# Transposing normed tokens by DMA instead of on TensorE in a hybrid decoder layer

### What does this kernel compute?

```python
def rms_norm(x, w):
    xf = x.astype(jnp.float32)
    y = xf * lax.rsqrt(jnp.mean(xf * xf, axis=-1, keepdims=True) + EPS)
    return (y * w.astype(jnp.float32)).astype(x.dtype)
...
def swiglu_ffn(x, w_up, w_down):
    gate, up = jnp.split(x @ w_up, 2, axis=-1)
    return (jax.nn.silu(gate) * up) @ w_down
...
def decoder_layer(x, ...):
    x = x + 0.5 * rms_norm(swiglu_ffn(rms_norm(x, ffn1_norm_pre), ffn1_w_up, ffn1_w_down), ffn1_norm_post)
    m, nk, nv, nc, ns = parallel_mixers(rms_norm(x, mix_norm_pre), w_in, ...)
    x = x + rms_norm(m, mix_norm_post)
    x = x + 0.5 * rms_norm(swiglu_ffn(rms_norm(x, ffn2_norm_pre), ffn2_w_up, ffn2_w_down), ffn2_norm_post)
    return x, nk, nv, nc, ns
```

### What was edited?

From the fifth tile on in both FFNs, and for all 17 tiles in the mixer's norm, the 8 TensorE transposes and the eviction from PSUM go. SyncE issues one transposing DMA per tile from `hb` to `hT` (or `hbm` to `hTm`), and VectorE multiplies the norm weight into the destination in place, SBUF to SBUF. `hb` comes free when the transfer has landed. The first four tiles of each FFN keep the TensorE path. A transfer into `hT` waits until the present group's last up product has been read. TensorE's waits for the mixer's PSUM banks go with the transposes. SyncE stores `hTm` of a tile one slot later than before, behind the next tile's work. The hunks left out declare the new semaphores and drop unused ones.

```diff
...
@@ -566,7 +566,6 @@
 def pe_down_first(q, k, w):
 
     e, S = q.e, k.sig
-    nxt = next_tiles(FFN_GROUPS, 0)
 
     def products(i, hh, j0, j1):
         for j in range(j0, j1):
@@ -580,19 +579,9 @@
         for i in range(3):
             for hh in range(2):
                 products(i, hh, j0, j1)
-        for m in ((0, 1), (2,), (3,), ())[part]:
-            q.wait_ge(*S['hb'].at(w, nxt[m]))
-            if m < 2 and w == 2:
-                q.wait_ge(*S['post'].at(1, 15))
-            if m >= 2:
-                q.wait_ge(*S['hT'].at(w, nxt[m - 2]))
-            pe_transpose(q, k, w, nxt[m], 6 + m % 2, k.hb[:, nxt[m] % 2, :])
-    q.wait_ge(*S['hT'].at(w, nxt[2]))
+    if w == 2:
+        q.wait_ge(*S['post'].at(1, 15))
     products(3, 0, 0, 22)
-    if w == 0:
-        q.wait_ge(*S['post'].at(0, 0))
-        pe_mixer_transpose(q, k, 0, 0)
-    q.wait_ge(*S['hT'].at(w, nxt[3]))
     products(3, 1, 0, 22)
 
 
@@ -624,27 +613,11 @@
                 q.wait_ge(*S['actT'].at(w, gi, i - 3))
             elif gi == 1:
                 q.wait_ge(*S['post'].at(w, i))
-                if w == 0 and i in (0, 2):
-                    q.wait_ge(*S['hT'].at('m', i // 2))
-            elif i == 1 and w == 0 and gi > 0:
-                q.wait_ge(*S['hT'].at('m', n0 - 2))
             elif i == 2 and gi > 0:
                 q.wait_ge(*S['post'].at(w, last_in_banks_4_5(gi - 1)))
             elif i in (1, 2) and w == 2 and gi == 0:
                 q.wait_ge(*S['post'].at(1, 14 if i == 1 else 16))
             pe_up(q, k, w, gi, i)
-            if w == 0 and gi > 1 and i == 4:
-                q.wait_ge(*S['post'].at(w, n0 - 1))
-                pe_mixer_transpose(q, k, n0 - 1, 6)
-            elif w == 0 and gi == 1 and i == 0:
-                q.wait_ge(*S['post'].at(w, 2))
-                pe_mixer_transpose(q, k, 1, 4)
-            elif w == 0 and gi == 1 and i == 3:
-                q.wait_ge(*S['post'].at(w, 3))
-                pe_mixer_transpose(q, k, 2, 6)
-            elif w == 0 and gi == 1 and i == 7:
-                q.wait_ge(*S['hT'].at('m', 2))
-                pe_mixer_transpose(q, k, 3, 6)
         q.wait_ge(*S['actT'].at(w, gi, 21))
         if gi == 0:
             pe_down_first(q, k, w)
@@ -654,24 +627,13 @@
             b = 6 if i % 2 == 0 else 4
             if i >= 2:
                 q.wait_ge(*S['post'].at(w, n - 2))
-            elif i == 0 and w == 0:
-                q.wait_ge(*S['hT'].at('m', n - 1))
             elif i == 0:
                 q.wait_ge(*S['post'].at(w, n - 1))
-            nxt = next_tiles(FFN_GROUPS, gi)
             for hh in range(2):
                 for j in range(22):
                     x = e.matmul(bank(k, b + hh), lhsT=k.actT[:, j, i * 128:(i + 1) * 128], rhs=k.wdn[:, j, hh * 512:(hh + 1) * 512],
                                  start=(j == 0), stop=(j == 21))
                 x.then_inc(*S['out_mm'].by(w, n, hh))
-                if hh == 0 and i == 0:
-                    pe_norm_transposes(q, k, w, nxt[:2], nxt)
-                elif hh == 0:
-                    pe_norm_transposes(q, k, w, normed_in(FFN_GROUPS, gi, i - 1), nxt)
-            if w == 0 and i >= 1:
-                if i >= 2:
-                    q.wait_ge(*S['hT'].at('m', n - 2))
-                pe_mixer_transpose(q, k, n - 1, 2)
 
 
 def wblock(kind, c):
@@ -1048,11 +1010,9 @@
 def pe_mixer(q, k):
     S = k.sig
     q.wait_ge(*S['cf_in'].at())
-    q.wait_ge(*S['hT'].at('m', 15))
     for p in PLAN:
         if p[0] == 'mtr':
             q.wait_ge(*S['post'].at(0, 16))
-            pe_mixer_transpose(q, k, 16, 6)
         elif p[0] == 'D':
             step, d = p[1], p[2]
             if step == 'ck':
@@ -1464,7 +1424,7 @@
     e.reciprocal(out=k.rstd[:, s:s + 1], in_=k.rstd[:, s:s + 1]).then_inc(*S['recip'].by(w, n))
     q.wait_ge(*S['recip'].at(w, n))
     if n >= 2:
-        q.wait_ge(*S['tr'].at(w, n - 2))
+        q.wait_ge(*transposed(k, w, n - 2))
     e.tensor_scalar(out=k.hb[:, s, :], in0=norm_source(k, w, n)[:, s, :], scalar1=k.rstd[:, s:s + 1], scalar2=None,
                     op0=ALU.mult).then_inc(*S['hb'].by(w, n))
 
@@ -1474,6 +1434,27 @@
     q.wait_ge(*S['tr'].at(w, n))
     e.tensor_tensor(out=k.hT[:, :, place * 128:(place + 1) * 128], in0=bank16(k, bankno).rearrange("p (c n) -> p c n", n=128),
                     in1=bc(k.gpreT[:, w, :].unsqueeze(2), [128, 8, 128]), op=ALU.mult).then_inc(*S['hT'].by(w, n))
+
+
+def transposed(k, w, n):
+
+    return k.sig['tr'].at(w, n) if n < 4 else k.sig['hT_in%d' % (n % 2)].at(w, n)
+
+
+def dve_gain(q, k, w, n, place):
+
+    e, S = q.e, k.sig
+    q.wait_ge(*transposed(k, w, n))
+    x = k.hT[:, :, place * 128:(place + 1) * 128]
+    e.tensor_tensor(out=x, in0=x, in1=bc(k.gpreT[:, w, :].unsqueeze(2), [128, 8, 128]), op=ALU.mult).then_inc(*S['hT'].by(w, n))
+
+
+def dve_mixer_gain(q, k, n):
+
+    e, S = q.e, k.sig
+    q.wait_ge(*S['hTm_in%d' % (n % 2)].at(n))
+    x = k.hTm[:, n % 2, :].rearrange("p (c n) -> p c n", n=128)
+    e.tensor_tensor(out=x, in0=x, in1=bc(k.gpreT[:, 1, :].unsqueeze(2), [128, 8, 128]), op=ALU.mult).then_inc(*S['hT'].by('m', n))
 
 
 def dve_mixer_hb(q, k, n):
@@ -1482,7 +1463,7 @@
     e.reciprocal(out=k.mrstd[:, :], in_=k.mrstd[:, :]).then_inc(*S['recip'].by('m', n))
     q.wait_ge(*S['recip'].at('m', n))
     if n >= 1:
-        q.wait_ge(*S['tr'].at('m', n - 1))
+        q.wait_ge(*S['hTm_in%d' % ((n - 1) % 2)].at(n - 1))
     e.tensor_scalar(out=k.hbm[:, :], in0=k.Xr[:, n % 2, :], scalar1=k.mrstd[:, 0:1], scalar2=None,
                     op0=ALU.mult).then_inc(*S['hb'].by('m', n))
 
@@ -1518,17 +1499,18 @@
 
     nxt = next_tiles(FFN_GROUPS, 0)
     for m in range(2):
-        dve_evict(q, k, w, nxt[m], m, 6 + m)
+        dve_gain(q, k, w, nxt[m], m)
     for m in range(2, 4):
         dve_hb(q, k, w, nxt[m])
     for m in range(2, 4):
-        dve_evict(q, k, w, nxt[m], m, 4 + m)
+        dve_gain(q, k, w, nxt[m], m)
     for i in range(4):
-        if w == 0 and i >= 1:
+        dve_post(q, k, w, i, FIRST_DOWN[i])
+        if w == 0 and i == 0:
+            dve_mixer_hb(q, k, 0)
+        if w == 0 and i >= 2:
+            dve_mixer_gain(q, k, i - 2)
             dve_mixer_hb(q, k, i - 1)
-        dve_post(q, k, w, i, FIRST_DOWN[i])
-        if w == 0 and i in (1, 2):
-            dve_mixer_evict(q, k, i - 1, FIRST_DOWN[2 * i - 2])
 
 
 def dve_ffn(q, k, w):
@@ -1543,11 +1525,11 @@
             e.tensor_tensor(out=k.actT[:, j, 0:T], in0=bank(k, (i % 3) * 2 + 1, T), in1=k.sg[i % 2][:, 0:T],
                             op=ALU.mult).then_inc(*S['actT'].by(w, gi, i))
             if w == 0 and gi == 1 and i == 4:
-                dve_mixer_evict(q, k, 2, 6)
+                dve_mixer_gain(q, k, 2)
             if w == 0 and gi > 0 and i == (4 if gi == 1 else 2):
                 dve_mixer_hb(q, k, n0 - 1)
             if w == 0 and gi > 0 and i == (9 if gi == 1 else 6):
-                dve_mixer_evict(q, k, n0 - 1, 6)
+                dve_mixer_gain(q, k, n0 - 1)
             for m in norm_at(w, gi, i - 1):
                 dve_hb(q, k, w, m)
         if gi == 0:
@@ -1556,14 +1538,14 @@
         for i in range(nt):
             n = n0 + i
             for m in nxt[:2] if i == 0 else normed_in(FFN_GROUPS, gi, i - 1):
-                dve_evict(q, k, w, m, nxt.index(m), nxt.index(m) % 2)
+                dve_gain(q, k, w, m, nxt.index(m))
             for m in normed_in(FFN_GROUPS, gi, i):
                 dve_hb(q, k, w, m)
             if w == 0 and i >= 1:
                 dve_mixer_hb(q, k, n - 1)
             dve_post(q, k, w, n, 6 if i % 2 == 0 else 4)
             if w == 0 and i >= 1:
-                dve_mixer_evict(q, k, n - 1, 2)
+                dve_mixer_gain(q, k, n - 1)
 
 
 def spread_plan():
@@ -1844,7 +1826,7 @@
     for p in SPREAD:
         if p[0] == 'mtr':
             dve_mixer_hb(q, k, 16)
-            dve_mixer_evict(q, k, 16, 6)
+            dve_mixer_gain(q, k, 16)
         elif p[0] == 'D':
             if p[1] == 'dec' and p[2] == 0:
                 q.wait_ge(*S['zero'].at())
@@ -2222,9 +2204,32 @@
     else:
         dst = k.x1_d[t] if ph == 0 else k.x2_d[t]
     e.dma_start(out=dst, in_=k.Xs4[s]).then_inc(*S['x_out%d' % s].by(ph, n))
-    if ph == 0:
-        q.wait_ge(*S['hT'].at('m', n))
-        e.dma_start(out=k.h1_d[t], in_=k.hTm[:, s, :]).then_inc(*S['h1_out%d' % s].by(n))
+
+
+def sp_mixer_transpose(q, k, n):
+
+    e, S = q.e, k.sig
+    q.wait_ge(*S['hb'].at('m', n))
+    if n >= 2:
+        q.wait_ge(*S['h1_out%d' % (n % 2)].at(n - 2))
+    e.dma_start_transpose(out=k.hTm[:, n % 2, :].rearrange("p (c n) -> p c n", n=128),
+                          in_=k.hbm[:, :]).then_inc(*S['hTm_in%d' % (n % 2)].by(n))
+
+
+def sp_mixer_store(q, k, n):
+
+    e, S = q.e, k.sig
+    q.wait_ge(*S['hT'].at('m', n))
+    e.dma_start(out=k.h1_d[FFN_SEQ[n]], in_=k.hTm[:, n % 2, :]).then_inc(*S['h1_out%d' % (n % 2)].by(n))
+
+
+def sp_transpose(q, k, w, gi, m):
+
+    e, S = q.e, k.sig
```

(21 more changed lines are left out.)

### Where does the old version spend its time?

One profiled execution on the slowest core, in us unless ns is written; L12 is line 12 of the kernel. 1 busy time (PEld: TensorE's weight loads), 2 busy tenths in 40 slices (PEclk: granted clock), 3 DMA queues, 4 the chain that ended last, 5 costly groups with the idle time before them and its releaser, 6 DMA issues.

```text
span 2020.4 us, 38354 instructions; the slowest of 8 cores (2010.7 to 2020.4 us)
## 1 busy us (share of the span) xinstructions
PE 1834.4 (91%) x14267; PEld 1058.9 (52%) x14267; DVE 784.6 (39%) x1413; ACT 800.6 (40%) x1590; POOL 398.9 (20%) x456
## 2 busy tenths in 40 slices
PE   5999989999868889889898876899999999999997
PEld 2444445555424656556666665555444444555553
DVE  2223232332245566575564645334432222222221
ACT  2324233423255566566564533244442132233221
POOL 1000010101122322322323334333341010101001
PEclk9999999999979999999898887899999999999999
DMA  8972050307210000000004173883489020202011
GB/s 155 190 165 100 11 144 22 108 13 161 83 51 22 9 7 28 12 7 15 10 7 44 49 135 103 200 225 127 119 190 212 20 94 21 95 21 94 23 42 42
DMA packets 66012, 160.55 MB, mean 79 GB/s; under 512 B 15395, under 2 KB 33315, under 8 KB 60806
## 3 DMA queue, kind: packets, MB, share of 16 engines
q1 hardware_dynamic: 48886, 107.12, 16.1%
q0 software_dynamic: 16944, 50.97, 15.6%
HBM read 168.37 MB, written 42.65 MB: 104 GB/s over the span
## 4 chain that ended last, share of the span: by engine, by line
PE 77%; DVE 6%; issue 6%; ACT 5%; DMA 3%; POOL 1%; DVEq 0%; SPq 0%; ACTq 0%; POOLq 0%; another core or an unknown queue 0%
PE ps L607 15%; PE ps L610 15%; PE ps L664 11%; PE ps L736 5%; PE ps L1099 5%; PE ps L573 3%; PE ps L1144 3%; PE ps L1106 2%; PE ps L906 2%; PE ps L936 1%; DVE acc L1608 1%; DMA Xr<-x_p 1%; PE ps L911 1%; PE ps L527 1%; DMA obC<-ob_d 1%
## 5 line engine op out<-in xcount | busy, mean ns | idle before, releaser
L607 PE MATMUL ps<-hT,wup 128*128 128x384 bf16 (+1 forms) x1760 | 362.3, 349 | 14.0 <-DMA wup<-w_up 6.6
L610 PE MATMUL ps<-hT,wup 128*128 128x384 bf16 (+1 forms) x1760 | 360.5, 348 | 0.0
L1543 DVE TENSOR_TENSOR actT<-ps,sg 128x384 bf16<-128x384 f32 (+1 forms) x220 | 134.1, 611 | 480.3 <-PE ps L610 414.8
L1885 POOL TENSOR_TENSOR Xr<-Xr,tmp 128x1024 f32<-128x1024 f32 x51 | 119.7, 2348 | 979.3 <-DVE tmp L1512 941.6
L1210 ACT ACTIVATE sg<-ps 128x384 bf16<-128x384 f32 (+1 forms) x220 | 117.0, 533 | 420.0 <-PE ps L607 416.6
L607 PEld LDWEIGHTS ps<-hT,wup 128*128 128x128 bf16 x1760 | 172.1, 98 | 166.9 <-issue 18.9
L664 PE MATMUL ps<-wdn,actT 128*128 128x512 bf16 x1144 | 251.0, 379 | 8.2 <-DVE actT L1543 8.2
L610 PEld LDWEIGHTS ps<-hT,wup 128*128 128x128 bf16 x1760 | 172.6, 98 | 152.5 <-issue 2.0
L736 PE MATMUL ps<-hB,wfm 128*128 128x512 bf16 (+1 forms) x840 | 181.2, 365 | 17.4 <-ACT acc L1262 7.6
L664 PEld LDWEIGHTS ps<-wdn,actT 128*128 128x128 bf16 x1144 | 110.6, 98 | 140.4 <-issue 11.2
L1193 ACT ACTIVATE junk<-ps 128x512 bf16<-128x512 f32 x102 | 60.8, 596 | 246.6 <-PE ps L664 160.9
(11 more groups left out here) (258 smaller groups left out, 2501.2 us busy)
## 6 DMA issues: line engine op xcount, KB each, us to landing
wup<-w_up POOLq DMA_DIRECT2D x22, 1024.0 KB, 21.5
x_d<-Xr SPq DMA_DIRECT2D x34, 512.0 KB, 4.7
Xr<-x_d SPq DMA_DIRECT2D x34, 512.0 KB, 4.5
Xr<-x_p SPq DMA_DIRECT2D x18, 512.0 KB, 5.1
Xn<-x_d SPq DMA_DIRECT2D x17, 512.0 KB, 5.1
y_p<-Xr SPq DMA_DIRECT2D x16, 512.0 KB, 2.7
Xn<-x_p SPq DMA_DIRECT2D x14, 512.0 KB, 6.7
wdn<-w_down POOLq DMA_DIRECT2D x4, 1536.0 KB, 61.9
```

Source lines behind the costliest of these rows:

```text
L607: x = e.matmul(bank(k, b, T), lhsT=k.wup[:, j, 0, c, :], rhs=k.hT[:, c, 0:T], start=(c == 0), stop=(c == 7))
L610: x = e.matmul(bank(k, b + 1, T), lhsT=k.wup[:, j, 1, c, :], rhs=k.hT[:, c, 0:T], start=(c == 0), stop=(c == 7))
L1543: e.tensor_tensor(out=k.actT[:, j, 0:T], in0=bank(k, (i % 3) * 2 + 1, T), in1=k.sg[i % 2][:, 0:T], op=ALU.mult).then_inc(*S['actT'].by(w, ...
L1885: e.tensor_tensor(out=k.Xs4[s], in0=k.Xs4[s], in1=normed(k, ph, n), op=ALU.add).then_inc(*S['x_add'].by(ph, n))
```

### How fast was the old version?

| | |
|---|---|
| time, median of 3 runs | 2032.02 us (2030.86 to 2033.13) |
| profiled execution, slowest core | span 2020.4 us (cores 2010.7 to 2020.4) |
| mean granted TensorE clock, that core | 0.964 |
| TensorE busy | 1834.4 us, 91% |
| VectorE busy | 784.6 us, 39% |
| ScalarE busy | 800.6 us, 40% |
| GpSimd busy | 398.9 us, 20% |
| chain that ended last | PE 77%, DVE 6%, issue 6%, ACT 5%, DMA 3%, POOL 1% |

### What happened to the run time?

New time over old: 1.0070, so slower.

The changed kernel is slower: 2052.14 us as the median of all 19 runs (before, over as many: 2032.02 us), and 1.0070 times the time of the kernel before where undisturbed runs are compared, with a 95% interval of 1.0050 to 1.0091. That is some 14 us more. The profiled execution has a span of 2044.5 us on its slowest core, against 2020.4 us, and the cores spread over 2012.0 to 2044.5 us where they spread over 2010.7 to 2020.4 us.

What follows compares the result with a forecast made beforehand. The prediction took TensorE to bound both feed-forward stages. 26 us of its work plus 14 us of waits, less 4 us of new waits, gave 36 us off 2032: 1996 us, range 1978 to 2050.

Steps and rivals of the forecast that it cites:

- 26 us of TensorE work: Both feed-forward layers and the mixer: taking away 344 of 408 transposes saves 26 us of TensorE work.
- 14 us of waits: Mixer's normed tile and its eviction: TensorE's waits of 19.5 us in all go, of which 14 us is counted as gain.
- 4 us of new waits: After the first group and at the mixer's start: VectorE waits for mixer transposes before posts and gates, adding 4 us.
- two mixer transfers ahead of the posts: After the first group: VectorE waits for two mixer transposes before posts and gates; 4 us with the mixer's start.
- 3 to 6 us for 256 KB transposed: SyncE's queue, 43 transfers: each transposing one takes 3 to 6 us; a plain one of 512 KB lands in 4.7 us.
- The strongest way to a slower kernel: Eight seams: a transposing transfer takes 12 us, losing 12 us at each; about 2092 us; chance of slower 0.18.
- down stages hide three transfers in a row: Down stages: three tiles last 29 us, which hides three transposing transfers in a row with their norms.
- 7.4 us were forecast: Second feed-forward layer: taking away 104 transposes saves 7.4 us of TensorE work.
- the mixer part as the larger gain: Mixer: 136 transposes worth 11.2 us go, with waits of 10.5 us for the normed tile, 4.6 and 4.4 us for eviction.

### Why was the prediction wrong?

The prediction was 1996 us, by 26 us of TensorE work and 14 us of waits taken away, less 4 us of new waits. The kernel became 0.7% slower, some 14 us. The step that failed is the last term, the 4 us of new waits: it took every transposing transfer to land in 3 to 6 us. The two stages in which VectorE stood behind transfers that landed late took 44 us longer on the slowest core, 27.5 us in one and 16.6 us in the other.

**The main cause.** One small transfer crawled among large ones, and an engine that works in order stood behind it. In the first FFN's last group the transposing transfer of one mixer tile was issued 4 us after the loads of the mixer's projection weights had begun. It landed after 39.1 us, where such a transfer took 3.1 us in the median. VectorE idled 32.7 us in front of that tile's gain (the multiplication by the norm weight), TensorE then waited 27.4 us for the products of the two halves (`actT`) that stand behind it in VectorE's program, and the up stage took 88.0 us instead of 60.5 us on the slowest core. With the same kernel, but the weight loads held back until that transfer had landed, no transposing transfer of the group took over 4.6 us on any core, and the time fell by 1.0%, from 1.0070 to 0.9967 times the kernel before. That is more than the whole measured loss.

Why the transfer crawled is shown in part. It goes in 1024 packets of 256 B, and on the five cores where the packets of the weights kept their usual length it landed after 13.2 to 15.2 us. A plain store to HBM of the same 256 KB in 128 packets of 2 KB, among the same loads in the kernel before, took at most 5.0 us. The Trainium skill, page "DMA: Bandwidth & Descriptors", section "Queues, rings and completion order", says that each DMA engine takes turns between the queues packet by packet. The trace agrees in kind, as the transfer in more and smaller packets was the one held longer; it was not one large packet for each small one, with 258 packets of the weights among 1024. Taking turns does not account for 26.2 to 41.1 us on the other three cores. There 15 or 16 packets of the weights took 5.3 to 17.7 us each, for 0.62 us as the median of 8 KB, so both transfers stood; what stopped them is open, and the runs show only that it does not happen with the weights behind the transfer. The Trainium skill's page "Advanced Engine Details and Errata", section "X-Bar Transpose (TRN2)", says that transposing transfers are as fast as regular ones. On quiet DMA engines the trace agrees, with 3.1 us for the transposed tile and 2.9 us for its plain store to HBM in the median of the changed kernel; among the weight loads it does not, with 13.2 to 41.1 us for the one and at most 5.0 us for the other.

**The second cause: the seam after the first group.** The prediction put 4 us on it, with the start of the mixer counted in. It cost 16.6 us in the second group's up stage of the slowest core, and 20 us up to the end of that stage in the medians of the cores. Its reason was looked for in the wrong place: the prediction named two mixer transfers ahead of the posts, the closing norms of the finished tiles, but it is the four gains of the next group's tiles, which stand in VectorE's program ahead of the first post. Their transfers could be issued only at 124.9 us, when SyncE had come through its wait for the down weights, and the first of them took 11.7 us to land beside the last weights, so the first post began at 145.9 us instead of 134.0 us. After the waits the clock was low for a time too: the granted clock of the stage was 0.91, for 1.00 before. With the first posts put ahead of the gains the stage took 85 to 88 us on the eight cores, where it had taken 98 to 100 us; it began 2 us later, so about 10 of the 20 us stayed lost. This alone did not move the time measurably (1.0060 for 1.0070), since the slowest core still met the weights; with both edits the kernel took 0.9897 times the time of the one before.

**The latency.** The prediction's "3 to 6 us for 256 KB transposed" holds for the typical transfer (3.1 us) and failed as a statement on all of them. It was set from the usual 4.7 us of a plain transfer, where the longest of 43 decides. The strongest way to a slower kernel was given as 12 us at each of eight seams; it was above all one transfer of 13 to 41 us, by core, in one place. That down stages hide three transfers in a row was right: from the second to the fourth group the changed kernel won 15.1 us on the slowest core, 10.5 us in the median of the cores.

**The TensorE work and the waits taken away.** The 26 us of work and 14 us of waits held in direction and were too large. In the second FFN 7.4 us were forecast and 5.5 us won, on all cores alike; the transposes ran between products, and taking them out gave back less than their busy time. At the same rate the 26 us come to some 19 us, an estimate. The stages outside these two losses won, in the medians of the cores, 10.5 us from the second to the fourth group, 6.0 us in the last down stage and 5.5 us in the second FFN, and 2.1 us in the last up stage once the weights came late: 24 us in all, against 40 us. So some 5 us are left for the waits. 8.7 us of these had lain at the start of the mixer, and there others for ScalarE came in their place; mixer and merge took 942.2 us before and 944.3 us after in the median. With both repairs together the measured gain is 17 to 21 us, with part of the loss after the first group still there (11.6 us of waits for VectorE's products on the slowest core).

**Which part did it.** With the FFN's tiles alone transposed by DMA the time was that of the kernel before (0.9993, 0.9975 to 1.0011). In the last group no FFN tile is transposed, so only the mixer's transfers could meet the weights. That kernel still lost 14 us up to the start of the second group's down stage, in the medians of the cores, and won it back elsewhere. The prediction priced the mixer part as the larger gain, for its waits; it was the part that lost.

### What carries over to other kernels?

Before a transfer is put in the way of an engine that works in order, look not at its usual landing but at what else moves through the DMA engines in the same microseconds; large loads on another queue held a transfer of small packets here for 13 to 41 us instead of 3, and one wait that lets the small transfer land first can be worth more than the change itself. Place what others wait for (here the closing norms of finished tiles) ahead of what waits for a transfer. And where the time is that of the slowest of several cores, a second loss hides the repair of the first, so try the repairs together as well as one by one.

### What did the runs show of the hardware?

- A transposing transfer of a 128x1024 bf16 tile within SBUF takes 1024 packets of 256 B, 1.2 us on SyncE's queue, and lands in 3.1 us (median of 17). Among weight loads in packets of 8 to 16 KB it landed after 13.2 to 41.1 us, by core; a plain store of 256 KB to HBM in 128 packets took at most 5.0 us there.
- On the cores where it landed after 26 us or more, 15 or 16 packets of the weights took 5.3 to 17.7 us each; on the five others none took over 2.9 us.
- The in-place gain reads two operands from SBUF. Most took 1.2 us, the same as from PSUM, but some took up to 3.4 us, and GpSimd's residual add, 2.33 to 2.37 us in every one of 51 instances before, now took up to 3.43 us (its total went from 119.7 to 130.0 us). These rows show it (shortest, median and longest in ns): the gain in the changed kernel, then the add before and after:

```profile
L1457 DVE TENSOR_TENSOR hTm<-hTm,gpreT x17: 1215/1216/3408, 164.0 to 614.6; 128x1024 bf16<-128x1024 bf16 x17
```

```profile
L1885 POOL TENSOR_TENSOR Xr<-Xr,tmp x51: 2334/2347/2367, 136.4 to 2014.3; 128x1024 f32<-128x1024 f32 x51
```

```profile
L1867 POOL TENSOR_TENSOR Xr<-Xr,tmp x51: 2335/2349/3427, 148.3 to 2038.3; 128x1024 f32<-128x1024 f32 x51
```

  The Trainium skill, page "SBUF — State Buffer", section "Who interferes with whom", says that a VectorE `tensor_tensor` with both inputs in SBUF contends with GpSimd's reads. The numbers agree; no run here took the contention away by itself.
- A stall of TensorE cost more than its own length. In the changed kernel TensorE stood from 488.7 to 516.1 us, and its granted clock went from full (2.4 GHz) to the lower level (1.2 GHz) at 492.6 us and back at 519.9 us; the first eight matmuls of 128x384 took 2.72 us, where they take 1.46 us at the full clock. With the weight loads held back TensorE worked throughout from 475 to 514 us, and the granted clock was 1.00 there. After a wait of 4.1 us in the second group, in the kernel with the first closing norms put ahead of the gains, eight matmuls of 128x512 took 3.57 us, and 1.89 us a little later:

```profile
168.79 3.57 PE L596 MATMUL ps<-hT,wup 128*128 128x512 bf16 x8 [4.09 <-DVE actT L1532]
172.16 2.85 PE L599 MATMUL ps<-hT,wup 128*128 128x512 bf16 x8
174.84 1.89 PE L596 MATMUL ps<-hT,wup 128*128 128x512 bf16 x8
```
